# A two-layer diffusion-transformer trunk: the modulation in blocks of 2048 columns with one turn to columns each, and the second layer's modulation in the first layer's attention

### What does this kernel compute?

```python
silu_c = jax.nn.silu(c)[:, None, :]
silu_cc = jax.nn.silu(c_ctx)
for l in range(DEPTH):
    mx = jnp.split(silu_c @ w_mod[l] + b_mod[l], 6, axis=-1)
    mc = jnp.split(silu_cc @ w_mod[l] + b_mod[l], 6, axis=-1)
    zx = modulate(rms_norm(x, norm1_g[l]), mx[0], mx[1])      # z * (1 + scale) + shift
    zc = modulate(rms_norm(h, norm1_g[l]), mc[0], mc[1])
    ...  # zx @ w_in, zc @ w_in; retention, window attention, chunk gating
    x = x + mx[2] * (jnp.concatenate([ret_x, att_x, cm_x], axis=-1) @ w_out[l])
    x = x + mx[5] * swiglu(modulate(rms_norm(x, norm2_g[l]), mx[3], mx[4]), w_gate[l], w_up[l], w_down[l])
    ...  # the same for the context h with mc, in the first layer only
return rms_norm(x, final_norm_g)
```

### Which lines change?

The modulation is now six blocks of 2048 columns (three for each layer). A block is eight loads (units) of [128, 2048], one for each of the eight slices `j` of the input features, so that one unit's four products hold four groups of 512 columns with the same `j`, and the bank accumulates over the eight units. A block has one turn: four small products against a `sel` of eight columns instead of two. Block 0 is made at the start, blocks 1 and 2 beside the first eight input panels. Blocks 3 to 5, the second layer's, move to the first layer's attention: 24 units in 12 pairs, each pair put between two groups of scores. As bank 4 is shared with the group norm there, every pair's result is copied or added to rows in SBUF (`mod_pair_out`), and the turns of the three blocks stand behind the first output panel. The units in attention use the buffers `raw[0]` and `raw[1]`, so output panels 1 and 2 are loaded behind the last units. The feed-forward keeps no modulation.

```diff
@@ loads
-            def load_modm(s, half, first=False):
-
-                if not first:
-                    sp.wait_ge(sem("use_mod"), M_FFN + 2 * s + half - 1)
-                sp.dma_start((raw_m, raw_m2)[half][:, :].rearrange("p (j n) -> p j n", j=4),
-                             mod_v[1][:, 4 * half:4 * half + 4, bass.ds(512 * (s + 1), 512)]).then_inc(sem(f"ld_mod{6 + half}"), 16)
+            def load_moda(u):
+
+                if u == 1:
+                    a_free(A_OUT[0] + 1)
+                else:
+                    sp.wait_ge(sem("use_mod"), M_FFN + u - 1)
+                of, j = mod_unit(u)
+                sp.dma_start((raw[1], raw[0])[u % 2][:, :], mod_v[:, 1, of, j, :]).then_inc(sem(f"ld_mod{6 + u % 2}"), 16)
...
-                if a == A_OUT[0] + 1:
-                    sp.wait_ge(sem("use_mod"), M_FFN - 1)
+                if a in (A_OUT[0] + 1, A_OUT[0] + 2):
+                    sp.wait_ge(sem("use_mod"), M_FFN + N_MODA - 2 + a - A_OUT[0])
@@ shared
+        MOD_PAIRS = [(0, 3), (1, 1), (1, 3), (2, 1), (2, 3), (3, 1), (3, 3), (4, 1), (4, 3), (5, 1), (5, 3), (6, 1)]
...
+        def pairs_before(n, c):
+            return sum(at < (n, c) for at in MOD_PAIRS)
@@ VectorE
+            def mod_pair_out(q):
+
+                dve.wait_ge(sem("use_mod"), M_FFN + 2 * q + 2)
+                rows, got = mod_rows_of(q // 4), ps[:, 4, :].rearrange("p (i n) -> p i n", i=4)
+                if q % 4:
+                    dve.wait_ge(sem("modrow_rdy"), 3 + q)
+                    ins = V.tensor_tensor(rows, rows, got, ALU.add)
+                else:
+                    ins = V.tensor_copy(rows, got)
+                ins.then_inc(sem("modrow_rdy"), 1)
...
@@ VectorE, attention: masked is the last step before the exponentials, inverse and transposed end the block before
                     gn_centre(j)
                     masked(n, 1)
+                    if l == 0 and (n, 1) in MOD_PAIRS:
+                        mod_pair_out(MOD_PAIRS.index((n, 1)))
                     inverse(n - 1)
...
                     transposed(n - 1, 4)
+                    if l == 0:
+                        mod_pair_out(MOD_PAIRS.index((n, 3)))
                     gn_scale(j)
@@ TensorE
-            def mod_half(half, src, slot, loads):
+            def mod_product(j, src, slot, loads, first, last_unit):
 
                 pe.wait_ge(sem(f"ld_mod{slot}"), 16 * loads)
                 for g in range(4):
-                    last = MM(ps[32 * g:32 * g + 32, MODBANK[0], :], cz[:, 4 * half + g, :], src[:, 512 * g:512 * g + 512],
-                              start=(half == 0), stop=(half == 1))
+                    last = MM(ps[32 * g:32 * g + 32, 4, :], cz[:, j, :], src[:, 512 * g:512 * g + 512],
+                              start=first, stop=last_unit)
                 last.then_inc(sem("use_mod"), 1)
...
             for q in range(2, 8):
-                if q % 2 == 0:
-
-                    mod_finish(q // 2 - 1)
                 start_panel(q)
-            mod_finish(3)
+            mod_finish(0)
@@ TensorE, input panels
-                            if h == 0:
-                                mod_finish(J_IN + p - 1)
-                            mod_half(h, (raw[1], raw_n)[h], (1, 5)[h], p + 2 - h)
+                            if h == 0 and type(p) is int and p == 4:
+                                mod_finish(1)
+                            if type(p) is int and p < 8:
+                                mod_product(mod_unit(2 * p + h)[1], (raw[1], raw_n)[h], (1, 5)[h], p + 2 - h,
+                                            p % 4 == 0 and h == 0, p % 4 == 3 and h == 1)
@@ TensorE, attention (gn_mean waits in the same way)
                         pe.wait_ge(sem(f"gsq_rdy{l}"), j + 1)
+                        if l == 0 and j:
+                            pe.wait_ge(sem("modrow_rdy"), 3 + pairs_before(j, 2))
                         MM(ps[:, 4, 0:n], blk, gsq[:, 0:n], start=True, stop=True).then_inc(sem(f"gvar_mm{l}"), 1)
...
+                def mod_pair(n, c):
+
+                    if l or (n, c) not in MOD_PAIRS:
+                        return
+                    q = MOD_PAIRS.index((n, c))
+                    if n < len(gn_jobs):
+                        pe.wait_ge(sem("oc_rdy0" if c == 1 else "gstd_rdy0"), n + 1)
+                    elif q:
+                        pe.wait_ge(sem("modrow_rdy"), 3 + q)
+                    for u in (2 * q, 2 * q + 1):
+                        mod_product(u % 8, (raw[1], raw[0])[u % 2], 6 + u % 2, u // 2 + 1, u % 2 == 0, u % 2 == 1)
+
...
                     scores(n, 1)
+                    mod_pair(n, 1)
                     transposed(n - 1, 0)
...
                     scores(n, 3)
+                    mod_pair(n, 3)
                     values(n - 1, 2)
@@ TensorE, output panels
                 out_step(0, first=True)
+                if l == 0:
+                    for b in (3, 4, 5):
+                        mod_finish(b)
@@ TensorE, feed-forward
-                        if l == 0 and h:
-                            ffn_mod(s, 1)
...
-                            pe.wait_ge(sem("ev_d0"), KC * (s - 1) + 1)
-                            ffn_mod(s, 0)
...
-                    if l == 0:
-                        mod_finish(J_FFN + s)
                     down(s - 1, 1 - par)
```

More of the change, by code:

```diff
@@ L115, in trunk @@
         zl = sb("zl", [P, KC, NT], F32R)
-        _, qf_f, _, _, oc, _, qf_b, _, _, gsq, _ = overlay([
+        _, qf_f, _, _, oc, modrow_a, qf_b, _, _, gsq, _ = overlay([
             ("raw_o", [P, 2, 2048], F32), ("qf_f", [P, 2, NT], F32), ("wh0_o", [P, 512], F32), ("wh1_o", [P, NT], F32), ("oc", [P, NT], F32),
@@ L135, in trunk @@
         cz = sb("cz", [P, KC, 32])
-        sel = sb("sel", [P, 2])
+        sel = sb("sel", [P, 4, 2])
         lg = sb("lg", [P, 16])
@@ L216, in slot_of @@
             return 2 * (tiles_before(n) + kk) + n + kv
-        hh, hl, gs, hf, raw_d, raw_m, wh_d, wl_d, raw_m2 = overlay([
+        hh, hl, gs, hf, raw_d, _, wh_d, wl_d = overlay([
             ("hh", [P, 2, 2, NT], F32R), ("hl", [P, 2, 2, NT], F32R), ("gs", [P, NT], F32), ("hf", [P, NT], F32),
-            ("raw_d", [P, 2048], F32), ("raw_m", [P, 2048], F32), ("wh_d", [P, 2, 1024], F32R),
-            ("wl_d", [P, 2, 1024], F32R), ("raw_m2", [P, 2048], F32)])
+            ("raw_d", [P, 2048], F32), ("pad_d", [P, 2048], F32), ("wh_d", [P, 2, 1024], F32R),
+            ("wl_d", [P, 2, 1024], F32R)])
         TH = SX // 2
@@ L281, in parts @@
             return [(0, SX, 0)] + ([(SX, NT, 1)] if l_or_w else [])
-        mod_v = [w_mod[l].rearrange("(p j) n -> p j n", j=KC) for l in range(DEPTH)]
+        mod_v = w_mod.rearrange("l (p j) (b n) -> p l b j n", j=KC, n=2048)
         win_v = [w_in[l].rearrange("(k p) n -> p k n", p=P) for l in range(DEPTH)]
@@ L294, in trunk @@
         A_GATE = [a + 4 for a in A_OUT]
-        N_MODB = 2 * NP_IN
+        N_MODB = 16
         B_UP = [0, FSTEPS]
@@ L300, in trunk, with mod_unit, mod_rows_of @@
         start_slot = [0, 1, 2, 3, 4, 2, 3, 4]
-        J_IN, J_FFN = 4, 4 + NP_IN
+        def mod_unit(u):
+            return u // 8, u % 8
+        N_MODA = 24
+        MOD_PAIRS = [(0, 3), (1, 1), (1, 3), (2, 1), (2, 3), (3, 1), (3, 3), (4, 1), (4, 3), (5, 1), (5, 3), (6, 1)]
+        def mod_rows_of(b):
+            return (tab[:, 0:4, :], tab[:, 4:8, :], modrow_a[:, :].rearrange("p (i n) -> p i n", i=4))[b]
+        def pairs_before(n, c):
+            return sum(at < (n, c) for at in MOD_PAIRS)
         PANEL_AT, panel_loads = {}, [0, 0]
@@ L333, in startup_panel @@
             def startup_panel(q):
-                J, half = q // 2, q % 2
-                sp.dma_start(start_bufs[q][:, :].rearrange("p (j n) -> p j n", j=4),
-                             mod_v[0][:, 4 * half:4 * half + 4, 512 * J:512 * J + 512]).then_inc(sem(f"ld_mod{start_slot[q]}"), 16)
+                sp.dma_start(start_bufs[q][:, :], mod_v[:, 0, 0, q, :]).then_inc(sem(f"ld_mod{start_slot[q]}"), 16)
             sp.dma_start(crow[:, 0, :], c[0].rearrange("(p j) -> p j", j=KC)).then_inc(sem("ld_c"), 16)
@@ L402, in load_modb @@
                 sp.wait_ge(sem("use_mod"), (2, 8)[b] if b < 2 else M_IN + b - 1)
[L403 to L406, removed]
+                of, j = mod_unit(b)
+                sp.dma_start((raw[1], raw_n)[b % 2][:, :], mod_v[:, 0, 1 + of, j, :]).then_inc(sem(f"ld_mod{(1, 5)[b % 2]}"), 16)
             def load_out(l, p):
@@ L472, in _ @@
             for p in range(NP_IN):
-                load_modb(2 * p + 1)
+                if 2 * p + 1 < N_MODB:
+                    load_modb(2 * p + 1)
                 if p + 1 < NP_IN:
                     load_in(0, p + 1)
+                if 2 * p + 2 < N_MODB:
                     load_modb(2 * p + 2)
@@ L482, in _ @@
                     load_out(l, p)
+                    if l == 0 and p == 0:
+                        for u in range(N_MODA):
+                            load_moda(u)
                 load_ffn(l, 0)
```

(96 more changed lines are left out.)

### Where does the old version spend its time?

One profiled execution on the slowest core, in us unless ns is written; L12 is line 12 of the kernel. 1 busy time (PEld: TensorE's weight loads), 2 busy tenths in 40 slices (PEclk: granted clock), 3 DMA queues, 4 the chain that ended last, 5 costly groups with the idle time before them and its releaser, 6 DMA issues.

```text
span 1760.7 us, 25693 instructions
## 1 busy us (share of the span) xinstructions
PE 1622.1 (92%) x10030; PEld 1350.5 (77%) x10030; DVE 817.6 (46%) x1335; ACT 586.0 (33%) x1011; POOL 624.8 (35%) x331
## 2 busy tenths in 40 slices
PE   4899997879799999999999998998689799999997
PEld 3678774548688888888888887877457689999986
DVE  3822356643433123232132336337643667676774
ACT  4222227641441212121111116333642543443333
POOL 1622241012232323232232321244003288787881
PEclk9899997889799999999999998999789899999998
DMA  8545420000413332223322210031100323232221
GB/s 289 186 150 165 146 72 25 1 1 24 167 48 120 120 120 95 75 68 119 119 96 95 95 48 25 25 96 49 24 1 25 119 74 136 78 119 95 73 94 48
DMA packets 122196, 155.26 MB, mean 88 GB/s; under 512 B 20352, under 2 KB 89872, under 8 KB 122128
## 3 DMA queue, kind: packets, MB, share of 16 engines
q1 hardware_dynamic: 120448, 153.70, 27.0%
q10 hardware_dynamic: 1680, 0.61, 0.1%
HBM read 152.21 MB, written 2.10 MB: 88 GB/s over the span
## 4 chain that ended last, share of the span: by engine, by line
PE 81%; DVE 8%; ACT 5%; issue 3%; DMA 1%; POOL 1%; DVEq 0%; SPq 0%; ACTq 0%; POOLq 0%
PE ps L1872 13%; PE ps L1873 13%; PE ps L1874 13%; PE ps L2183 4%; PE ps L2184 3%; PE ps L2185 3%; PE ps L2289 3%; PE ps L2291 3%; PE ps L2290 3%; PE ps L1797 2%; PE ps L2306 2%; PE ps L2307 2%; PE ps L2308 2%; PE ps L2091 2%; PE ps L2069 2%
## 5 line engine op out<-in xcount | busy, mean ns | idle before, releaser
L522 POOL TENSOR_TENSOR wl<-raw,wh 128x1024 fp32r<-128x1024 f32 (+1 forms) x182 | 366.7, 2026 | 718.9 <-ACT wh L647 718.9
L1872 PE MATMUL ps<-zh,wh 128*128 128x512 f32 x1248 | 436.6, 350 | 9.0 <-POOL zl L522 5.7
L1873 PE MATMUL ps<-zl,wh 128*128 128x512 f32 x1248 | 433.3, 347 | 0.0
L1874 PE MATMUL ps<-zh,wl 128*128 128x512 f32 x1248 | 429.6, 344 | 0.0
L1872 PEld LDWEIGHTS ps<-zh,wh 128*128 128x128 f32 x1248 | 237.0, 190 | 68.7 <-issue 28.9
L647 ACT ACTIVATE wh<-raw 128x1024 fp32r<-128x1024 f32 (+1 forms) x182 | 155.0, 868 | 338.7 <-PE ps L1874 233.1
L1874 PEld LDWEIGHTS ps<-zh,wl 128*128 128x128 f32 x1248 | 236.1, 189 | 31.0
L1873 PEld LDWEIGHTS ps<-zl,wh 128*128 128x128 f32 x1248 | 236.9, 190 | 28.3
L1730 DVE TENSOR_TENSOR hf<-gs,ps 128x512 f32<-128x512 f32 (+1 forms) x44 | 22.4, 551 | 269.5 <-ACT gs L1081 269.5
L522 POOL TENSOR_TENSOR wl_d<-raw_d,wh_d 128x1024 fp32r<-128x1024 f32 x42 | 104.3, 2503 | 116.4 <-ACT wh_d L647 116.4
L1749 DVE SCALAR_TENSOR_TENSOR xT<-ps,modcol,xT 128x512 f32<-128x512 f32 (+1 forms) x176 | 104.1, 616 | 63.2 <-PE ps L2185 61.8
(11 more groups left out here) (292 smaller groups left out, 2988.2 us busy)
## 6 DMA issues: line engine op xcount, KB each, us to landing
raw<-in_w_gate_dram SPq DMA_DIRECT2D x22, 1024.0 KB, 5.5
raw<-in_w_up_dram SPq DMA_DIRECT2D x22, 1024.0 KB, 7.2
raw_m<-in_w_mod_dram SPq DMA_DIRECT2D x22, 1024.0 KB, 5.0
raw_d<-in_w_down_dram SPq DMA_DIRECT2D x21, 1024.0 KB, 5.0
raw<-in_w_in_dram SPq DMA_DIRECT2D x14, 1024.0 KB, 5.3
raw<-in_w_mod_dram SPq DMA_DIRECT2D x11, 1024.0 KB, 5.8
raw_n<-in_w_mod_dram SPq DMA_DIRECT2D x9, 1024.0 KB, 5.0
raw<-in_w_out_dram SPq DMA_DIRECT2D x32, 256.0 KB, 4.2
```

The source lines that it names most:

```text
L522: nc.gpsimd.tensor_tensor(dst, src, hi.bitcast(F32), ALU.subtract).then_inc(sem(done), 1)
L1872: MM(dst, wt_h[:, h, w], zh[:, k, c0:c1], start=(k == 0), stop=False)
L1873: MM(dst, wt_h[:, h, w], zl[:, k, c0:c1], start=False, stop=False)
L1874: last = MM(dst, wt_l[:, h, w], zh[:, k, c0:c1], start=False, stop=(k == KC - 1))
```

### What were the times without the change?

| | before |
|---|---|
| time, median of 3 runs | 1758.16 us (1757.76 to 1759.81) |
| span of the profiled execution | 1760.7 us |
| TensorE busy | 1622.1 us (92%) |
| VectorE busy | 817.6 us (46%) |
| ScalarE busy | 586.0 us (33%) |
| GpSimd busy | 624.8 us (35%) |
| read from HBM | 152.21 MB |
| chain that ended last, by engine | TensorE 81%, VectorE 8%, ScalarE 5% |

### Did it help?

Run time stayed within half a per cent, down by 0.40%.

The changed kernel takes 1754.23 us (median of 11 runs, 1749.70 to 1756.26), the kernel before 1762.01 us beside it (11 runs, 1754.11 to 1766.88). The ratio is 0.9960, with a 95% interval of 0.9945 to 0.9975: about 8 us faster at the median (7.8 us, 0.4%), where 24 us were forecast. The profiled executions lie 7.0 us apart, with spans of 1760.7 and 1753.7 us.

What follows compares the result with a forecast made beforehand. The prediction took TensorE as the bound in the first layer's feed-forward, busy 593.1 of 605.0 us. Its terms, -35 - 10 - 4 + 22 + 3 = -24 us, gave 1734 us, range 1719 to 1747 us.

Steps and rivals of the forecast that it cites:

- the feed-forward, forecast -35 us: First layer's feed-forward: TensorE never rests, so removing 23.2 us of products and eleven turns (10.1 us), plus some waiting, saves 35 us.
- the output panels, forecast +3 us: First layer's output projection: three turns placed there add 3 us.
- attention, forecast +22 us: First layer's attention: 24 products (25 us of TensorE) and twelve VectorE turns, a third hidden, lengthen it by 22 us.
- the input panels, forecast -10 us: First layer's input panels: fewer turns and products save 8.5 us, about 10 us with waits.
- nine turns become two and two of eighteen products go: 8.5 us: Input panels: seven turns at 0.92 us and two products at 1.06 us leave, saving 8.5 us before waits.
- the start, forecast -4 us: Kernel start: three of four turns go and products run earlier; nearly full DMA engines limit the saving to 4 us.
- the products can now run earlier: Kernel start: products no longer stand behind a turn awaiting VectorE's 4.95 us reciprocal, freeing the buffer for a 5.44 us load.

### Why was the prediction right in its large terms and wrong in the sum?

**The main cause of the small gain** is that 17 us of expected savings at the start and in the input panels did not come. The turn of block 2 had been put in front of the last input panel (8.5 us came back when it alone was moved), and the first norm was held back by a late load (3.8 us came back when the start's loads alone were cut into shorter pieces). These two are 12.3 of the 17 us. The trade itself worked as argued: the feed-forward lost 34.0 us (596.7 to 562.7), and attention and output panels took 24.5 us back.

**Right: the feed-forward, forecast -35 us, measured -34.0 us.** The step was that TensorE never rests there, so that work taken out shortens it one for one. It was busy for 593.2 of 596.7 us, and the 22 products (23.2 us) and 11 turns (10.5 us) that left were worth their 33.7 us.

**Right: the output panels, forecast +3 us, measured +2.7 us,** for three turns of 3.05 us in all.

**Right in size, by luck in part: attention, forecast +22 us, measured +21.8 us.** The step was that a third of the work, 25 us of products and twelve row copies, would hide in TensorE's idle time of some 32 us. The products took 30.4 us, 1.27 us each instead of 1.06, as part of them ran at the lower clock. And nothing hid on balance: TensorE was idle for 30.8 us of the stretch before and 31.1 us after. The growth stayed below 30.4 us because the other matmuls took 83.9 instead of 92.8 us, while the mean granted clock rose from 0.83 to 0.87. How much of these 8.9 us is the clock is not shown. Two misses, a product 5 us too cheap and a hiding that did not happen, were made up by a gain that the forecast did not have. With products, loads, copies and the waits for the shared bank left out, the stage was back at 123.6 us and the kernel took 1732.2 instead of 1754.2 us.

**Wrong: the input panels, forecast -10 us, measured -0.3 us.** The step that failed is "nine turns become two and two of eighteen products go: 8.5 us". It counted what turns cost and not where the remaining ones stand. Before, each turn stood behind the first half of the next panel, and in that half's shadow VectorE made the row copy. The changed kernel has block 2's turn between panels 7 and 8, the last two. There TensorE waited 5.4 us while ScalarE and VectorE finished panel 7 and its rotary embedding and then the copy, and it came back at the lower clock (turn 1.87 instead of 0.92 us, matmuls 0.43 instead of 0.24 us). With the turn put behind the first half of panel 8, the stage fell from 208.8 to 200.3 us: 8.8 us under the kernel before, so the 8.5 us counted for turns and products were there to be had.

**Wrong: the start, forecast -4 us, measured +3.4 us.** The step that failed is "the products can now run earlier". Two things went against it. First, a row of the modulation's matrix now arrives in pieces of 8 KB instead of 2 KB. The chunk-gating weights, a load of 512 KB that shares the DMA engines from another queue, landed at 28.3 us, and TensorE waited 3.7 us for them with the norm's matmuls behind. The reciprocal slid from 32.1 to 35.8 us. With only the start's loads cut to 2 KB pieces again, that wait was gone and the first input panel began at 58.2 us instead of 62.0 us. The Trainium skill says in DMA: Bandwidth & Descriptors, section "Queues, rings and completion order", that each DMA engine takes turns between queues and drains a whole packet before it switches. The run with 2 KB pieces fits it: with longer pieces on one queue the load on the other came later, by more than 3 us here.

Second, even then the start was 58.2 us and the kernel before had 58.6 us: three turns fewer bought 0.4 us. The last product did run earlier, but only by 1.8 us (at 45.18 instead of 46.95 us): in place of 5.7 us for row copies and 1.0 us for a load, TensorE now waited 7.7 us for three loads. The rest was lost behind it. The step overlooked what else ends there. Behind the reciprocal GpSimd multiplies eight tiles and then splits the first weights. Timeline of GpSimd in the kernel with 2 KB pieces:

```profile
37.08 14.15 POOL L581 TENSOR_TENSOR xin<-xT,nrb_s 128x768 f32<-128x768 f32 x8 [36.62 <-DVE nrb_s L1192]
51.19 4.82 POOL L531 TENSOR_TENSOR wl<-raw,wh 128x1024 fp32r<-128x1024 f32 x2
```

VectorE's modulation of the same tiles in that kernel:

```profile
51.30 2.51 DVE L1288 TENSOR_SCALAR nxz_s<-xin,acol,modcol 128x512 f32<-128x512 f32 x1
...
53.73 2.42 DVE L1288 TENSOR_SCALAR nxz_s<-xin,acol,modcol 128x256 f32<-128x256 f32 x1
```

GpSimd's splits in the kernel before, and the same two operations of VectorE there, from the chain of waits:

```profile
51.24 4.63 POOL L522 TENSOR_TENSOR wl<-raw,wh 128x1024 fp32r<-128x1024 f32 x2
```

```profile
53.65 2.84 DVE nxz_s L1270 x2
```

With 2 KB pieces each of these two operations, one of 512 and one of 256 columns, took as long as one of GpSimd's two splits (4.82 us for both) running beside it; of all 16 operations of this line before, the median was 0.54 us. They began 2.3 us earlier than in the kernel before (51.30 against 53.65 us) and ended only 0.3 us earlier (56.15 against 56.49 us): both met a split of GpSimd, where in the kernel before only the first did. That this pairing is what ate 2 us of the gain is read from the traces; no run shows it by itself. The Trainium skill, SBUF — State Buffer, section "SBUF: two separate sides", describes the port pair that VectorE and GpSimd share as an exclusive lock held for a whole instruction. The rows agree: the splits ended at 53.53 and 56.01 us, the two operations beside them at 53.81 and 56.15 us.

**The sum.** -24 us forecast, 9.7 us less from the input panels, 7.4 us less at the start, and the other stages within 1 us of each term, give -7 us. Of the 17.1 us, 12.3 are shown by a run; of the start 3.6 us are left, which the load waits and the pairing with GpSimd explain as read from the traces, and of the input panels 1.2 us, whose cause stays open. The range of 1719 to 1747 us did not hold 1754 us, as it allowed for no newly made wait outside attention. With the turn put later and the start's loads in 2 KB pieces the kernel took 1744.3 us, 15 us under the kernel before (1759.15 us beside it).

### What carries over to other kernels?

When a change removes many small dependent steps, look at where the few remaining ones now stand: a step that needs another engine's result belongs behind work that covers its making, and a gap costs its length and then the slow clock behind it (5.4 + 3.1 us here). Where a load's pieces grow, look at the loads on other queues beside it, since one that arrives late holds everything in program order behind it. And for every term of a saving name the chain that ends there next, as the start's GpSimd chain showed: what stands behind a gone wait may be another chain of the same length.

### What did the runs show of the hardware that was not expected?

The second layer's attention and output panels, whose program none of these edits touched, took 158.3 us in the kernel before, with block 2's turn alone put later, and with the modulation left out of the first layer's attention. With the later turn and the 2 KB pieces together they took 158.0 us, but in the changed kernel 152.7 us and with 2 KB pieces alone 152.1 us. The windows of the kernel before and of the changed one, in this order, each over that whole stretch:

```profile
1227.60:1385.90 158.30, 124.02 (x698) 87.70 (x696) 79.17 (x129) 73.17 (x133) 33.95 (x16) 0.84 0.14 40
```

```profile
1223.40:1376.10 152.70, 120.31 (x700) 85.58 (x697) 79.24 (x129) 73.00 (x133) 33.93 (x16) 0.86 0.14 42
```

VectorE, ScalarE and GpSimd did the same work in the same time, within 0.2 us. TensorE was granted 0.86 instead of 0.84 of its clock and was 3.7 us less busy. In such a stretch of short gaps the same program may meet the clock's two levels differently from one execution to another. Not all of it reaches the sum: in the changed kernel the second layer's input panels took 154.7 instead of 152.6 us and what follows the stretch 377.6 instead of 374.8 us, so that the whole layer took 685.0 against 685.7 us. With 2 KB pieces alone it took 680.4 us, and there some 5 us stayed. The eleven executions of the changed kernel show the same spread: their spans go from 1747.8 us, at a mean granted clock of 0.952, to 1754.3 us at 0.948. So two single executions can lie some 6 us apart, nearly as much as the whole gain of this change, and part of that can come from a stage that no edit touched. That is why the readings above rest on the stages.
